# Front and selected attention of the second block in one program block, the first two score units ahead of the value tile

## What was changed

The function `stage_attention` becomes `attention_parts`, which opens no block of its own: it returns `scores`, `exps` and `shift` and one function for each engine's remaining work, and `stage_front` calls these at the end of its engines' programs. So front and attention are one program block. In the front, TensorE now issues the scores of units 0 and 1 between the compressed scores and the value projection; VectorE takes their maxima right after it has read the compressed scores out of PSUM and ahead of the compressed probabilities' sums and normalisation; ScalarE takes their exponentials right behind the compressed ones and ahead of the copies of the value tile. To leave PSUM banks 0 to 3 to these two units, the value projection goes to banks 6 and 7 and the transposes of the compressed probabilities to banks 4 and 5. GpSimd's squares start once VectorE has read the compressed scores. The first transposes of the attention wait for ScalarE's copy of the transposed compressed probabilities, and the clearing of semaphores by SyncE moves. The bodies of `flip`, `mix`, `projected`, `copy`, `out` and `norm` are those of before; `scores`, `exps`, `shift` and `link` get the engine as an argument.

```diff
+            def attention_parts(F, S, N, front_done):
...
+                def scores(pe, u):
+                    n, combos, nc_, w = shape(u)
+                    if u >= 2:
+                        pe.wait_ge(S.probs, u - 1)
+                    r_ = region(u)
+                    for c_, (r, s) in enumerate(combos):
+                        for g in range(2):
+                            nc.tensor.matmul(r_[:, g, c_ * w:(c_ + 1) * w], q2[half(g), r, n * P:(n + 1) * P],
+                                             ksw[half(g), s, 0:w], start=(c_ == 0), stop=False)
+                    for g in range(2):
+                        last = nc.tensor.matmul(
+                            r_[:, g, :].rearrange("p (c t) -> p c t", c=nc_)[:, :, n * P:w], constb("ident"),
+                            constb("up").unsqueeze(1).to_broadcast([P, nc_, P]), start=False, stop=True)
+                    last.then_inc(S.scores, 1)
+                def exps(act, u):
+                    n, combos, nc_, w = shape(u)
+                    act.wait_ge(S.shift, u + 1)
+                    if u >= 3:
+                        act.wait_ge(S.flipped, 2 * (u - 3) + 2)
+                    for g in range(2):
+                        for c_ in range(nc_):
+                            i = g * nc_ + c_
+                            last = nc.scalar.activation(pr[:, u % 3, g, c_ * w:(c_ + 1) * w],
+                                                        region(u)[:, g, c_ * w:(c_ + 1) * w], A.Exp,
+                                                        bias=st_bias[:, u, i:i + 1], scale=ASCALE,
+                                                        accum_out=st_sum[:, u, i:i + 1])
+                    last.then_inc(S.probs, 1)
+                def gpsimd(pool):
+                    v = y2[:, NT4:, :]
+                    pool.wait_ge(F.dve_out, front_done["D"])
+                    nc.gpsimd.tensor_tensor(mlp_squares, v, v, O.mult).then_inc(S.pooled, 1)
+                    pool.wait_ge(S.pooled, 1)
+                    nc.gpsimd.tensor_tensor(mlp_squares[:, 0:2, :], mlp_squares[:, 0:2, :], mlp_squares[:, 2:4, :],
+                                            O.add)
+                    for n in range(NB):
+                        qs = slice(n * P, (n + 1) * P)
+                        pool.wait_ge(S.squares, 4 * n + 4)
+                        nc.gpsimd.tensor_tensor(attn_squares[:, 0:2, qs], attn_squares[:, 0:2, qs],
+                                                attn_squares[:, 2:4, qs], O.add)
+                def sync(sp):
+                    sp.wait_ge(S.flipped, 1)
+                    sp.wait_ge(S.probs, 3)
+                    sp.wait_ge(S.shift, 3)
+                    sp.wait_ge(S.pooled, 1)
+                    sp.sem_clear(N.range)
+                def tensor(pe):
...
+                    for s in range(2, NU_ + 3):
+                        if s < NU_:
+                            scores(pe, s)
+                        if s == 2:
+                            pe.wait_ge(F.act_out, front_done["A"])
+                        if s < NU_ + 2:
+                            flip(s - 2)
+                        if s == NU_ + 1:
+                            projected(0, (6, 7))
+                        if s >= 3:
+                            mix(s - 3)
+                        if s == NU_:
+                            stream2.ready(pe, u_wo)
+                            pe.wait_ge(S.probs, NU_ - 1)
+                            pe.wait_ge(S.operand, KT - NT4)
+                            projected(0, (4, 5))
+                    projected(1, (4, 5, 6, 7))
+                def scalar(act):
...
+                    for s in range(2, NU_ + 3):
+                        if s < NU_:
+                            exps(act, s)
+                        if s >= 3:
+                            out(s - 3)
+                        if s < NU_ + 2:
+                            copy(s - 2)
+                        if 4 <= s < KT:
+                            nc.scalar.activation(ah[s], y2[:, s, :], A.Copy, scale=vec2("mlp_g", s - NT4))\
+                                .then_inc(S.rms_high, 1)
+                def vector(dve):
...
+                    for s in range(1, NU_ + 3):
+                        if 2 <= s < NU_:
+                            shift(dve, s)
+                        if s < NU_ + 1:
+                            norm(s - 1)
+                        if s >= 3:
+                            out(s - 3)
+                        if 5 <= s <= KT:
+                            k = s - 1
+                            dve.wait_ge(S.rms_high, s - 4)
+                            nc.vector.scalar_tensor_tensor(al[k], y2[:, k, :], vec2("mlp_g", k - NT4),
+                                                           ah[k].bitcast(f32), O.mult, O.subtract)\
+                                .then_inc(S.operand, 1)
+                return scores, exps, shift, (sync, gpsimd, tensor, scalar, vector)
                 split_units = sorted(names)
 
                 def pair(name):
-                    return PS[:, 2 * (at[name] % 3):2 * (at[name] % 3) + 2, :]
+                    b = {"vt": 6, "turn": 4}.get(name, 2 * (at[name] % 3))
+                    return PS[:, b:b + 2, :]
 
                 def flat(name):
                     return pair(name).rearrange("p b n -> p (b n)")
@@ -2330,12 +2569,17 @@
 
                 def both(v):
                     return v.unsqueeze(1).to_broadcast([P, 2, L])
+                scores, exps, shift, rest = attention_parts(S, *stage_sems(),
+                                                            {"D": emptied("cmp")[1], "A": emptied("turn")[1]})
+                rest_sync, rest_pool, rest_tensor, rest_scalar, rest_vector = rest
 
                 with nc.Block() as block:
                     @block.sync
                     def _(sp):
                         sp.sem_clear(N.range)
                         stream2.load(sp, base + 2, base + 16)
+                        rest_sync(sp)
 
                     @block.gpsimd
                     def _(pool):
@@ -2350,6 +2594,7 @@
                                 .then_inc(S.pooled, 1)
                         pool.wait_ge(S.rms_root, 1)
                         nc.gpsimd.memset(kcB, 0.0).then_inc(S.ready, 1)
+                        rest_pool(pool)
 
                     @block.tensor
                     def _(pe):
@@ -2510,8 +2755,12 @@
                             m = constb("cmp")[:, n * 32:(n + 1) * 32].unsqueeze(1).to_broadcast([P, 8, 32])
                             last = nc.tensor.matmul(sc[:, n, :, :, :].rearrange("p g r k -> p (g r) k"), constb("ident"), m, start=False, stop=(n % 2 == 1))
                         last.then_inc(S.pe_tile, 1)
+                        for u in range(2):
+                            pe.wait_ge(S.dve_out, emptied(f"mlp{u}")[1])
+                            scores(pe, u)
                         tokens("vt")
                         begin("turn")
+                        pe.wait_ge(S.dve_out, emptied("cmp")[1])
                         pe.wait_ge(S.probs, 1)
                         pe.wait_ge(S.weights, 1)
                         for n in range(NB):
@@ -2519,6 +2768,7 @@
                                 last = nc.tensor.transpose(flat("turn")[:, (2 * n + g) * P:(2 * n + g + 1) * P],
                                                            e[:, n, g, :], ident)
                         last.then_inc(S.pe_tile, 1)
+                        rest_tensor(pe)
 
                     @block.scalar
                     def _(act):
@@ -2589,6 +2839,8 @@
                         act.wait_ge(S.dve_out, emptied("cmp")[1])
                         ef = e.rearrange("p n g x -> p (n g x)")
                         nc.scalar.activation(ef, ef, A.Exp).then_inc(S.weights, 1)
+                        for u in range(2):
+                            exps(act, u)
                         finished("vt")
                         for i in range(NB):
                             last = nc.scalar.activation(vt2[:, i, :], flat("vt")[:, i * 256:(i + 1) * 256], A.Copy,
@@ -2597,6 +2849,7 @@
                         finished("turn")
                         nc.scalar.activation(pcT.rearrange("p n g q -> p (n g q)"), flat("turn"), A.Copy)\
                             .then_inc(S.act_out, 1)
+                        rest_scalar(act)
 
                     @block.vector
                     def _(dve):
@@ -2730,6 +2983,8 @@
                         link(nc.vector.tensor_scalar(st[:, 1, :], st[:, 0, :], NEG / 10, -ASCALE, O.max, O.mult))
                         nc.vector.scalar_tensor_tensor(ex, sc, ASCALE, st[:, 1, :].unsqueeze(2).to_broadcast([P, 32, 32]),
                                                        O.mult, O.add).then_inc(S.dve_out, 1)
+                        for u in range(2):
+                            shift(dve, u)
                         dve.wait_ge(S.weights, 1)
                         link(nc.vector.tensor_reduce(st[:, 2, :], ex, AX, O.add))
```

(132 more changed lines are left out.)

203 lines of the change are left out of this document (removed).

## What the kernel has to compute

```python
for i in range(DEPTH):
    a = rms_norm(h, pre_mix_g[i])
    z = a @ w_in[i]
    zq, zkc, zvc, zks, zvs, zkw, zvw, zg, zu, zv = jnp.split(z, split_at, axis=-1)
    q = rope_partial(zq.reshape(B, S, N_ATTN_HEADS, HEAD_DIM), pos)
    kc, vc = compress(kv(zkc), ...), compress(kv(zvc), ...)        # 31 compressed keys and values
    k_sel, k_win = rope_partial(kv(zks), pos), rope_partial(kv(zkw), pos)
    gates = jax.nn.sigmoid(zg.reshape(B, S, N_ATTN_HEADS, N_BRANCH))
    attn = nsa_attention(q, rope_partial(kc, cmp_pos), vc, k_sel, kv(zvs), k_win, kv(zvw), gates)
    mlp = spatial_gating(zu, zv, gmlp_ln_g[i], gmlp_ln_b[i], gmlp_ws[i], gmlp_bs[i])
    mix = jnp.concatenate([rms_norm(attn, ...), rms_norm(mlp, ...)], axis=-1) @ w_o[i]
    h = h + rms_norm(mix, post_mix_g[i])
    ...  # convolved feed-forward part and a gated term
```

## Baseline

| | us |
|---|---|
| median of 3 runs (lowest, highest) | 2400.64 (2399.89, 2401.41) |
| profiled execution: time, span | 2400.08, 2398.3 |
| TensorE, VectorE, ScalarE, GpSimd busy | 2261.8 (94%), 1459.7 (61%), 1088.5 (45%), 224.5 (9%) |
| mean granted TensorE clock over the span | 0.977 |
| maximum of unit 0, small scale after it (L2930), first pass, second pass | 0.61, 1.80 |
| the same operation on unit 2, first pass, second pass | 0.17, 0.17 |
| GpSimd's squares at the start of the attention block (L2776, then L2778), each pass | 3.60, then 2.34 or 2.35 |
| last operation of the compressed scores on VectorE before their exponential (L2731), first pass | starts at 1078.09, takes 1.23 |

### Profiler output for the unedited kernel

One profiled execution on the slowest core, in us unless ns is written; L12 is line 12 of the kernel. 1 busy time (PEld: TensorE's weight loads), 2 busy tenths in 40 slices (PEclk: granted clock), 3 DMA queues, 4 the chain that ended last, 5 costly groups with the idle time before them and its releaser, 6 DMA issues. The chain is left out here.

```text
span 2398.3 us, 36129 instructions
## 1 busy us (share of the span) xinstructions
PE 2261.8 (94%) x15278; PEld 1867.7 (78%) x15278; DVE 1459.7 (61%) x2260; ACT 1088.5 (45%) x1735; POOL 224.5 (9%) x104
## 2 busy tenths in 40 slices
PE   7999889799999986998999999999998999999998
PEld 5888657588998966886688888877885688888886
DVE  2133584748778777366677666257466667667256
ACT  3221373557667665136534333255136534334253
POOL 0000101533333320101000000000101000000000
PEclk8999999899999998999999999999999999999999
DMA  9112105222111213230113222222230023232321
GB/s 375 54 54 70 36 2 210 106 71 63 54 48 60 63 36 112 105 112 13 49 70 106 101 93 99 103 106 73 104 115 10 19 71 106 88 106 88 114 106 53
DMA packets 35201, 205.19 MB, mean 86 GB/s; under 512 B 3936, under 2 KB 5472, under 8 KB 14816
## 3 DMA queue, kind: packets, MB, share of 16 engines
q1 hardware_dynamic: 35040, 202.88, 23.9%
HBM read 200.77 MB, written 2.10 MB: 85 GB/s over the span
## 5 line engine op out<-in xcount | busy, mean ns | idle before, releaser
L312 PE MATMUL ps<-a_high,w_high 128*128 128x512 f32 (+1 forms) x1680 | 626.1, 373 | 28.3 <-DVE a_low L2633 18.3
L313 PE MATMUL ps<-a_low,w_high 128*128 128x512 f32 (+1 forms) x1680 | 618.5, 368 | 0.0
L314 PE MATMUL ps<-a_high,w_low 128*128 128x512 f32 (+1 forms) x1680 | 618.3, 368 | 0.0
L2251 DVE TENSOR_TENSOR w_low<-raw_ring,w_high 128x2048 fp32r<-128x2048 f32 x102 | 233.7, 2291 | 269.1 <-ACT w_high L2245 264.7
L312 PEld LDWEIGHTS ps<-a_high,w_high 128*128 128x128 f32 x1680 | 317.9, 189 | 91.0 <-DVE w_low L2251 19.7
L313 PEld LDWEIGHTS ps<-a_low,w_high 128*128 128x128 f32 x1680 | 318.1, 189 | 53.2 <-issue 1.4
L314 PEld LDWEIGHTS ps<-a_high,w_low 128*128 128x128 f32 x1680 | 318.0, 189 | 52.6
L2245 ACT ACTIVATE w_high<-raw_ring 128x2048 fp32r<-128x2048 f32 x102 | 195.2, 1913 | 343.0 <-PE ps L314 253.3
L312 PE MATMUL ps<-x_high,place_high 128*128 128x512 f32 (+1 forms) x576 | 202.5, 352 | 7.0 <-DVE x_low L327 4.8
L313 PE MATMUL ps<-x_low,place_high 128*128 128x512 f32 (+1 forms) x576 | 198.2, 344 | 0.0
L314 PE MATMUL ps<-x_high,place_low 128*128 128x512 f32 (+1 forms) x576 | 197.9, 344 | 0.0
(11 more groups left out here) (403 smaller groups left out, 4263.3 us busy)
## 6 DMA issues: line engine op xcount, KB each, us to landing
raw_ring<-w_dram SPq DMA_DIRECT2D x110, 1024.0 KB, 4.9
arena<-w_dram SPq DMA_DIRECT2D x26, 1024.0 KB, 7.8
place_raw<-wc_dram SPq DMA_DIRECT2D x48, 512.0 KB, 3.6
place_raw<-w_dram SPq DMA_DIRECT2D x11, 1024.0 KB, 4.9
ab_raw<-w_dram SPq DMA_DIRECT2D x10, 1024.0 KB, 5.1
x<-xT_dram SPq DMA_DIRECT2D x4, 512.0 KB, 13.8
out_dram<-x SPq DMA_DIRECT2D x1, 2048.0 KB, 7.2
arena<-r_dram SPq DMA_DIRECT2D x2, 992.0 KB, 5.9
```

The lines of the kernel that those rows point to most:

```text
L312: nc.tensor.matmul(out, wh, xh, start=start, stop=False)
L313: nc.tensor.matmul(out, wh, xl, start=False, stop=False)
L314: return nc.tensor.matmul(out, wl, xh, start=False, stop=stop)
L2251: nc.vector.tensor_tensor(self.low(n), self.raw(n), self.high(n).bitcast(f32), O.subtract)\
```

## Forecast, written ahead of the run

TensorE was taken to bound the kernel, idling around the change and then running at half clock. Gains of 6.2 us in the first pass and 8.6 in the second, 14.8 together, gave 2386 us, range 2383 to 2391.

## Measured

The kernel now needs 0.72% less time.

The changed kernel took 2382.88 us (median of 4 runs, 2382.10 to 2384.73) against 2400.26 us of the kernel before: a ratio of 0.9928, 95% interval 0.9911 to 0.9945, 17.4 us or 0.72% faster. A second series gave 2379.87 us against 2400.44 us, ratio 0.9920 (0.9907 to 0.9934). The profiled execution has a span of 2380.6 us, 17.7 us under that of before. VectorE, ScalarE and GpSimd are busy about as long as before (1459.7 to 1464.1, 1088.5 to 1088.8, 224.5 to 224.4 us). TensorE's busy time went from 2261.8 to 2253.7 us and its mean granted clock from 0.977 to 0.981, with as many products as before. So of the 17.7 us some 9.6 are idle time of TensorE that is gone, and 8.1 are the same products in less time.

The account below looks back on a forecast made before the run.

Parts of the forecast that it names:

- The moved scores cost 3.3 us where they go: Units 0 and 1's scores, ahead of the value projection: cost TensorE 3.3 us, as at full clock in their old place.
- Behind the transposes the chain takes about 7.8 us: From the compressed transposes' start to the first product with values: about 7.8 us, where 17.3 and 19.75 were measured before.
- its own terms: Behind the compressed transposes: ScalarE's copy 2.7 us, unit 0's transposes 1.1, unit 3's scores 1.5-1.7, wait 1.5, unit 1's transposes 1.1.
- 6.2 and 8.6: Gains forecast for the first and second pass, in us, with the chain and moved scores together taking 11.1 us.
- The loop behind keeps the gain, as its waits stay the same: In the steady loop behind the first units: waits unchanged, so the 14.8 us gain is kept.
- The sum of the two stretches, 14.8 us, is the whole difference: Both passes' gains, 6.2 and 8.6 us, sum to 14.8 and give about 2386 us.
- the strongest way to a slower kernel: Two maxima beside GpSimd's squares delay the compressed transposes some 8 us per pass, half clock 2.7 more: 2407 us; slower 0.02.

## Afterwards

### Why the prediction was right in direction and too small

It forecast 2386 us, 14.6 us faster, with a range of 2383 to 2391. The kernel took 2382.88 us, 17.4 us faster, and 2379.87 us in a second series: just under the range, then 3 us under it.

**The main cause** of the gain is that idle TensorE time, and half clock behind it, went away between the transposes of the compressed probabilities and the first product with values of each pass's attention. That distance went from 17.3 and 19.75 us to 7.54 us in each pass; with the moved scores counted, the stretch from the compressed scores to the first values went from 32.9 and 35.3 us to 26.4 us twice, 15.5 us in all of the 17.7 us by which the profiled spans differ. Of the 15.5 us, 9 are idle time of TensorE (12.1 us before, 3.2 after, both passes), and 6.5 are the same products in less time (56.1 and 49.6 us busy), at a granted clock of 1.00 where it was 0.90 and 0.86. Three parts share the gain, and each is needed: with the first two units put back behind the value projection the kernel took 2390.25 us and the two stretches were 7.6 us longer together than with the whole change; with a program block of its own for the rest of the attention it took 2390.0 us and they were 6.5 us longer; with GpSimd's squares held back 2393.35 us and 8.3 us. The three add to 22.4 us, more than the 15.5 us: undoing any one of them brings back a wait of TensorE and half clock behind it (idle time of 7.4, 7.7 and 9.7 us in the two stretches).

Point by point:

- *The moved scores cost 3.3 us where they go.* Right: from the compressed scores to the transposes there are 18.83 us (1070.93 to 1089.76) and there were 15.58 (1071.12 to 1086.70), 3.25 more.
- *Behind the transposes the chain takes about 7.8 us.* Right: 7.54 us in both passes (its own terms add to 7.9 to 8.1), with a wait of 1.27 us in front of unit 1's transposes where about 1.5 had been put. So the two passes gave 6.5 and 9.0 us, where 6.2 and 8.6 were forecast.
- *The loop behind keeps the gain, as its waits stay the same.* Nearly: from the first values to the tail's first sum the first pass went from 80.2 to 79.7 us, 0.5 us more won; the second stayed at 79.7.
- *The sum of the two stretches, 14.8 us, is the whole difference.* This is the step that failed, in size: all other parts were put at nothing. By spans the difference was 17.7 us, 2.9 more: 0.7 us more in the stretches, 0.5 in the loop, 0.2 ahead of the change, and 1.5 us between the first pass's tail's first sum and the second pass's compressed scores (605.97 to 604.45 us), a part that the change does not touch. There TensorE waits 4.78 us in both kernels and then ran at half clock (0.50) for 5.7 us in one profile and 2.7 in the other. That half clock makes about 1.4 of the 1.5 us. It does not go with the change: with filler products in the kernel before, and none of the change, the part took 604.6 us and the half clock 2.7; with the merged block and the units put back the part took 606.3 us. (There the half clock behind that wait lasted 3.3 us, but the clock was at 0.50 once more, from 1233.6 to 1236.9 us in the first pass's tail, where the changed kernel has 1.00.) So this part outside the change varies by 2 us from one profile to the next. Up to the first pass's compressed scores, where nothing was changed, the eight profiles took 1069.4 to 1072.9 us, and the second profile of the changed kernel, 3.2 us shorter than the first, has the same stretches and gains only ahead of them and in the second pass's tail. The range had left only 3 us under the forecast for all this, and which side such differences fall on is chance.
- *GpSimd's squares are a danger to the change.* The prediction named them only as the strongest way to a slower kernel. They do fall beside the maxima and stretch two small scales to 2.54 and 1.32 us, but VectorE is still done 1.2 us ahead of the transposes, so the delay of 8 us per pass that this rival needed did not come. It did not say that their earlier start is itself part of the gain. That they ran beside the first maxima of the attention was a cost of the kernel before: unit 0's scale, 0.17 us alone, took 1.80 us on the path in the second pass against 0.61 in the first, which is half of the 2.4 us by which the second pass was longer. (The other half came ahead of it: the first scores of unit 0 ran at half clock in the second pass, 1.97 us against 1.16.) And the units ahead need it: with them ahead, two blocks and the squares at the second one's start the kernel took 2399.95 us, ratio 0.9999 (0.9991 to 1.0008), no gain at all. The chain of 7.8 us rested on an undisturbed normalisation, 1.66 us, which beside the squares took 3.81.

The Trainium skill, on its page SBUF — State Buffer, section Who interferes with whom, states that VectorE and GpSimd share a pair of SBUF ports as an exclusive lock, so that the second one to issue blocks until the first has ended, where VectorE's instruction has two inputs in SBUF (against a GpSimd instruction that reads SBUF) or is a scale in a two-port mode, and that a reduction never contends. The traces here agree: the scale and the small product of a unit (4 or 8 columns) ended within 0.03 us of GpSimd's product each time, while the maximum over PSUM beside it took its usual 1.23 us. Which one issued first is not seen each time: with the rest of the attention in a block of its own and the squares at its start, the eight scales of the normalisation are recorded 0.02 us ahead of GpSimd's second product and still take 3.81 us.

What stays open: what full clock would gain if the waits stayed (products that kept TensorE busy in the waits held the clock at 0.99 in the stretches, but overran the wait, and the time stayed at 2400.16 us, ratio 1.0004, 0.9995 to 1.0013), and what the earlier squares or the merged block would bring alone, without the other two parts; neither was run.

### What to carry to other kernels

Before work is moved ahead, list what runs beside it in its new place and what now runs beside the work that follows: here the place of GpSimd's squares decided between no gain (2399.95 us) and 10 us (2390.0), both with the units ahead and two blocks. Where several waits stand in a row in front of one chain, undo each part by itself, since here they did not add up. And leave room in a range for the clock behind waits that the change does not touch.

### What had not been expected of the hardware

A scale or a small product of 8 columns on VectorE, 0.17 us alone, took up to 3.37 us beside one GpSimd product, and ended with it each time; a reciprocal of 8 columns beside the same product took its usual 0.20 us. The clock fell behind short waits too: with the rest of the attention in a block of its own and the squares early, waits of 1.96 and then 1.84 us, with busy stretches between them, were followed by half clock (unit 1's transposes 1.93 us and not 1.11), while in the changed kernel 0.31 and 1.27 us left it at 1.00.
